# Gate rows as a stream, first values early, second values requested before the third keys

**Profile.** The page is one execution under the profiler, slowest core; times in us unless marked ns, Lnnn a source line. Parts: engine busy times, 40 slices in busy tenths (PEclk is TensorE's granted clock), DMA queues, the critical chain, the costliest instruction groups (busy, mean ns, idle before and its releaser), DMA issues.

```text
span 589.5 us, 11835 instructions
## 1 busy us (share of the span) xinstructions
PE 556.8 (94%) x4490; PEld 481.4 (82%) x4490; DVE 420.6 (71%) x884; ACT 249.9 (42%) x526; POOL 63.4 (11%) x160
## 2 busy tenths in 40 slices
PE   6999998899999989898999999989999999999993
PEld 4999997675765756666567899989999999999993
DVE  5774696478796876968629967987788888854432
ACT  5441422333140430404372164666777657743321
POOL 1000002612111221111100000011112111200000
PEclk9999999899999999899999999999999999999996
DMA  8799984879999999999994147045654444484402
GB/s 287 224 348 372 326 285 136 296 258 348 379 384 381 378 386 378 385 380 386 393 392 69 43 136 250 1 143 170 197 188 157 143 142 140 153 227 157 139 1 80
DMA packets 107835, 142.10 MB, mean 241 GB/s; under 512 B 13181, under 2 KB 70665, under 8 KB 107788
## 3 DMA queue, kind: packets, MB, share of 16 engines
q1 hardware_dynamic: 60124, 91.41, 44.3%
q10 hardware_dynamic: 46896, 47.71, 24.7%
q0 software_dynamic: 768, 2.36, 1.1%
HBM read 137.50 MB, written 6.32 MB: 244 GB/s over the span
## 4 chain that ended last, share of the span: by engine, by line
PE 64%; SPq 14%; DVE 12%; DMA 4%; issue 4%; ACT 2%; DVEq 0%; ACTq 0%
PE ps L654 11%; PE ps L656 11%; PE ps L655 11%; PE ps L623 7%; SPq L479 7%; SPq L470 4%; PE ps L992 4%; PE ps L994 4%; PE ps L993 4%; SPq L462 2%; DVE arena_k L1378 2%; PE ps L797 2%; PE ps L833 2%; DVE wlo L1677 2%; DMA arena_k<-in_cache_diff_k 1%
## 5 line engine op out<-in xcount | busy, mean ns | idle before, releaser
L654 PE MATMUL ps<-xhi,whi 128*128 128x288 f32 x288 | 85.3, 296 | 2.1 <-DVE wlo L1677 2.1
L655 PE MATMUL ps<-xlo,whi 128*128 128x288 f32 x288 | 85.0, 295 | 0.0
L656 PE MATMUL ps<-xhi,wlo 128*128 128x288 f32 x288 | 84.7, 294 | 0.0
L1378 DVE STREAM_TRANSPOSE arena_k<-arena_k 128x1024 f32<-128x1024 f32 x64 | 75.9, 1221 | 11.9 <-DMA arena_k<-in_cache_diff_k 11.9
L623 PE MATMUL ps<-hT,wbuf 128*128 128x288 f32 x256 | 68.8, 424 | 0.0
L623 PEld LDWEIGHTS ps<-hT,wbuf 128*128 128x128 f32 x256 | 49.2, 197 | 14.6 <-issue 1.6
L654 PEld LDWEIGHTS ps<-xhi,whi 128*128 128x128 f32 x288 | 54.0, 187 | 2.3 <-DVE wlo L1677 2.3
L654 PE MATMUL ps<-xhi,phi 128*128 128x288 f32 x184 | 54.7, 297 | 0.1
L655 PE MATMUL ps<-xlo,phi 128*128 128x288 f32 x184 | 54.3, 295 | 0.0
L656 PEld LDWEIGHTS ps<-xhi,wlo 128*128 128x128 f32 x288 | 54.2, 188 | 0.0
L656 PE MATMUL ps<-xhi,plo 128*128 128x288 f32 x184 | 54.1, 294 | 0.0
(11 more groups left out here) (268 smaller groups left out, 1243.4 us busy)
## 6 DMA issues: line engine op xcount, KB each, us to landing
arena_k<-in_cache_moba_k SPq DMA_DIRECT2D x64, 256.0 KB, 7.0
arena_k<-in_cache_diff_k SPq DMA_DIRECT2D x64, 256.0 KB, 8.4
wbuf<-in_w_up ACTq DMA_DIRECT2D x16, 1024.0 KB, 7.2
arena_v<-in_cache_moba_v SPq DMA_DIRECT2D x56, 256.0 KB, 8.5
arena_v<-in_cache_diff_v SPq DMA_DIRECT2D x56, 256.0 KB, 9.5
wbuf<-in_w_down ACTq DMA_DIRECT2D x8, 1408.0 KB, 6.2
wbuf<-in_w_in ACTq DMA_DIRECT2D x8, 1024.0 KB, 11.8
wbuf<-in_w_gate ACTq DMA_DIRECT2D x8, 1024.0 KB, 12.9
```

Source lines behind the costliest of these rows:

```text
L654: mm(ps[:, q, 0:TOK], high[:, k, :], xhi[:, k, :], start=(k == 0), stop=False)
L655: mm(ps[:, q, 0:TOK], high[:, k, :], xlo[:, k, :], start=False, stop=False)
L656: last = mm(ps[:, q, 0:TOK], low[:, k, :], xhi[:, k, :], start=False, stop=(k == DT - 1))
L1378: v.transpose(keys[:, g, :], keys[:, g, :]).then_inc(k_turned, 1)
```

**Starting point.**

| what | value |
|---|---|
| median of 3 executions | 592.79 us (590.39 to 593.02) |
| profiled execution: time, span | 591.32 us, 589.5 us |
| TensorE clock granted, mean share of full | 0.984 |
| busy share of the span: PE, VectorE, ScalarE, GpSimd | 94%, 71%, 42%, 11% |
| DMA: moved, mean rate | 142.10 MB, 241 GB/s |
| DMA rate in the slices from 147 to 295 us | 348 to 393 GB/s |
| chain that ended last: PE, SyncE's queue, VectorE, DMA | 64%, 14%, 12%, 4% |

**Task.**

```python
def moba_sample(q, k_new, v_new, pool_k, pool_v, page_table, bias_t):
    kfull = pool_k[page_table[:, :nbp * ppb]].reshape(DB, nbp, MOBA_BLOCK, H, Dh)
    ...
def diff_sample(q, k_new, v_new, pool_k, pool_v, page_table, bias_t, lam):
    kp = pool_k[page_table].reshape(DB, P, N_HEADS_B, 2, HEAD_DIM)
    vp = pool_v[page_table].reshape(DB, P, N_HEADS_B, 2 * HEAD_DIM)
    ...
def merge(h, oa, ob, w_gate, w_out_a, w_out_b, w_out):
    g = jax.nn.sigmoid((h @ w_gate).astype(F32)).astype(h.dtype)
    ga, gb = jnp.split(g, 2, axis=-1)
    return (ga * (oa @ w_out_a) + gb * (ob @ w_out_b)) @ w_out

def layer_forward(x, conv_prev, attend, ...):
    h = rmsnorm(x, nrm_a)
    qa, ka, va, qd, kd, vd = project(h, w_in_l)
    oa, ob = attend(qa, ka, va, qd, kd, vd)
    x = x + merge(h, oa, ob, w_gate_l, w_oa, w_ob, w_o)
    f, conv_new = conv_ffn(rmsnorm(x, nrm_f), conv_prev, w_up_l, cw, cb, w_dn)
    return x + f, ...
# y = rmsnorm(layer output, norm_final), for prompt and sample tokens
```

**Change tried.** The gate projection is issued by rows (one of a tile's 8 matmuls is a row) in portions of 1 to 8 between other work, and ends in the sixth pass of the loop instead of the seventh. TensorE multiplies the first sequence's values ahead of the loop, before the second gate tile, and SyncE asks for the second sequence's values before the third sequence's first keys. ScalarE's gate copies and the first two sigmoids change place to suit. At the end, the last squares go to the sum by a matmul of their own in place of an addition on VectorE, and a few operations change order.

```diff
+class Rows:
+    def take(self, n):
+        rows = range(self.done, min(self.done + n, 16 * DT))
+        self.done = rows.stop
+        return [divmod(r, DT) for r in rows]
@@ sync
                 load_k(1, half, later)
+            load_v(1, later)
             third = page_ids(2)
             load_k(2, 0, third)
             for b in range(1, DB):
                 ids, later = later, third
                 if b < LAST:
                     load_k(b + 1, 1, later)
-                load_v(b, ids)
+                if b > 1:
+                    load_v(b, ids)
                 if b + 2 < DB:
                     third = page_ids(b + 2)
                     load_k(b + 2, 0, third)
@@ tensor
-            def p_gate(m):
+            gate_rows = Rows()
+
+            def p_gate(n):
+                for m, k in gate_rows.take(n):
+                    if m == k == 0:
+                        pe.wait_ge(q_copied, 2)
+                    if k == 0:
+                        pe.wait_ge(w_in[m // 2 % 2], W_GATE + 16 * (m // 4 + 1))
+                        pe.wait_ge(in_taken, 4 + T_GATE + m)
+                    last = mm(ps[:, 7, 0:TOK], slot_gate(m // 2 % 2)[:, k, m % 2 * P:m % 2 * P + P], h[k],
+                              start=(k == 0), stop=(k == DT - 1))
+                    if k == DT - 1:
+                        last.then_inc(tile_ready, 1)
@@
-            p_gate(0)
+            p_gate(8)
             for u in range(1, 3):
                 p_first(u)
                 p_second(u)
+                if u == 1:
+                    s_sums(0, 0)
+                    for half in range(2):
+                        s_values(0, 0, half)
                 if u == 2:
                     s_keys(1, 0)
-                p_gate(u)
+                p_gate(8)
             for b in range(DB):
                 u, e = 3 + 2 * b, b % 2
                 if b < LAST:
                     s_keys(b + 1, 1)
                 p_first(u)
-                s_sums(b, e)
-                s_values(b, e, 0)
+                if b > 0:
+                    s_sums(b, e)
+                    s_values(b, e, 0)
                 if b < LAST:
                     s_stats(b + 1)
-                s_values(b, e, 1)
+                if b > 0:
+                    s_values(b, e, 1)
+                p_gate(4)
                 if b < LAST:
                     s_maxima(b + 1)
+                p_gate(4)
                 p_second(u)
-                p_gate(u)
+                p_gate(4)
                 p_first(u + 1)
+                p_gate(1)
                 s_turn_out(b)
+                p_gate(3)
                 if b + 2 < DB:
                     s_keys(b + 2, 0)
                 p_second(u + 1)
-                p_gate(u + 1)
+                p_gate(4)
@@
-            token_sums(sq[:, 0, :], y_added, y_summed)
+            pe.wait_ge(y_added, DT - 2)
+            pe.wait_ge(y_squared, DT)
+            for n in (0, 2, 1):
+                t0, cnt = TOKENS[n]
+                for part in (0, DT - 1):
+                    last = mm(ps[0:cnt, 7, n:n + 1], sq[:, part, t0:t0 + cnt], ones[:, 0:1],
+                              start=(n == 0 and part == 0), stop=(n == 1 and part > 0))
+            last.then_inc(y_summed, 1)
             turn_y(DT - 1)
@@ scalar
             for b in range(DB):
-                u, e = 3 + 2 * b, b % 2
+                u, e, m = 3 + 2 * b, b % 2, 3 + 5 * (b // 2) + 2 * (b % 2)
+                if b == LAST:
+                    act.wait_ge(in_taken, 4 + T_OA)
+                    open_gates(8, 12)
+                    open_gates(20, 24)
+                if e == 1:
+                    p_gate(m)
                 if b < LAST:
                     s_exp(b + 1, 1 - e)
+                if e == 0:
+                    p_gate(m)
                 p_half(u)
+                if e == 1:
+                    p_gate(m + 1)
                 if b < LAST:
                     shuffle(b + 1, 1 - e)
-                p_gate(u)
+                if e == 0:
+                    p_gate(m + 1)
                 p_half(u + 1)
-                p_gate(u + 1)
+                if e == 1:
+                    p_gate(m + 2)
...
+                if p == 15:
+                    square_y(6)
...
-            square_y(6)
             square_y(7)
@@ vector
+                if p == 15:
+                    add_y(5)
+                    add_y(6)
...
-            add_y(6)
-            add_y(7)
...
             dve.wait_ge(y_copied, 14)
+            v.tensor_scalar(ynat[:, 0, 0:7 * P], ynat[:, 0, 0:7 * P], yrr[:, 0:1], None, ALU.mult).then_inc(y_out[0], 1)
             dve.wait_ge(y_turned, DT)
...
             dve.sem_inc(y_scaled, 1)
-            v.tensor_scalar(ynat[:, 0, 0:7 * P], ynat[:, 0, 0:7 * P], yrr[:, 0:1], None, ALU.mult).then_inc(y_out[0], 1)
```

More of the change, by code:

```diff
@@ L122, in early, with __init__ @@
     return isinstance(c, int) and c < 2
+class Rows:
+    def __init__(self):
+        self.done = 0
+    def take(self, n):
+        rows = range(self.done, min(self.done + n, 16 * DT))
+        self.done = rows.stop
+        return [divmod(r, DT) for r in rows]
 class Tally:
@@ L1150, in _, with open_gates @@
                 p_gate(u)
+            def open_gates(m0, m1):
+                fn(gT[:, m0:m1, :], gT[:, m0:m1, :], ACT.Sigmoid).then_inc(gated, 1)
             for b in range(DB):
-                u, e = 3 + 2 * b, b % 2
+                u, e, m = 3 + 2 * b, b % 2, 3 + 5 * (b // 2) + 2 * (b % 2)
[5 more added lines that the diff above has]
+                    p_gate(m)
                 if b < LAST:
                     s_exp(b + 1, 1 - e)
+                if e == 0:
+                    p_gate(m)
                 p_half(u)
+                if e == 1:
+                    p_gate(m + 1)
                 if b < LAST:
                     shuffle(b + 1, 1 - e)
-                p_gate(u)
+                if e == 0:
+                    p_gate(m + 1)
                 p_half(u + 1)
-                p_gate(u + 1)
[L1161 to L1166, removed]
+                if e == 1:
+                    p_gate(m + 2)
             act.wait_ge(o_taken, 4 * DB)
@@ L1812, in _ @@
                     lower_down(p + 3)
-                if p >= 6 and p % 4 in (2, 3):
+                if 6 <= p < 15 and p % 4 in (2, 3):
                     add_y(p // 4 * 2 - 2 + p % 2)
-            add_y(6)
-            add_y(7)
             own(v.memset(ysum[:, 2:3], 1.0))
```

**Estimate beforehand.** The cache's page transfers were taken to bound the kernel between 105 and 300 us. Transfers +2 us, gates -0.3 and the end -0.8 summed to about +1 us: 593.8 us, between 588 and 598.5 us.

**Outcome.** The edit cost 1.3% of the run time.

The changed kernel takes 598.74 us (597.62 to 600.2) against 591.59 us for the kernel before, run beside it: a ratio of 1.013, with a 95% interval of 1.0078 to 1.0183. It is slower by about 7 us, where +1 us was forecast, and the time lies just above the range. The profiled execution has a span of 597.3 us, 7.8 us more than before.

The account below looks back on a forecast made before the run.

Parts of the forecast that it names:

- +2 us for the transfers: DMA queue during attention: old hole filled, later hole opened, nearly cancelling; transfers afterwards run about 2 us later.
- -0.3 us for the gates: After attention: gates that are out of the seventh pass save perhaps 0.3 us.
- -0.8 us for the new end: Kernel end: one addition of three and its wait leave the chain, less a longer matmul, 0.8 us saved.
- the hole at 120 to 140 us: Transfers from 120 to 135 us: some 5 us unused; asking sooner for the second values fills about 4 us.
- The new hole: Transfers after about 152.5 us: second values gone before the fourth keys' request at about 157.5 us, some 6 us empty.
- The fourth keys' request: SyncE's queue: request moves from 152.5 to about 157.5 us, behind the scoring of the third keys' first half.
- from there the queue is saturated in both kernels, and the gates' new places cost nothing: Rest of attention after the new hole: transfers saturated in both kernels, so moving the gates costs nothing.

**Why the forecast missed.**

The forecast was +1 us, from +2 us for the transfers, -0.3 us for the gates and -0.8 us for the new end. Measured were +7 us.

The change is slow for two causes of about equal size. The first values now stand on TensorE ahead of the second keys' scoring. And the gate rows are denser, 20 in a pass of the loop instead of 16, so that the passes wait for TensorE, and they end before attention does. Without the reordering of values and keys, the rows and the new end took 596.60 against 590.30 us (ratio 1.0102, 1.0076 to 1.0128); the reordering alone took 596.23 against 590.30 us (1.0095, 1.0057 to 1.0132). In the profiles they put the end of attention off by 3.8 and 4.0 us, and the change as a whole by 7.7 us.

**The first values' place.** They are about 5 us of matmuls (3.64 us, 1.03 us and the sums). Before, they lay in the first pass, behind the second keys' scoring and ahead of a small matmul for which VectorE must first find the maxima of the scores. Now they stand ahead of that scoring, on the path of every later request. Moved alone, with all else as before, they took the kernel from 590.90 to 594.77 us (ratio 1.0056, 1.0031 to 1.008). In that run's profile the second half of the second keys is scored 3.5 us later (136.78 against 133.32 us). At the maxima 1.1 us of this is left, since the values no longer stand there; but in their old place TensorE now pauses for 1.28 and 1.11 us, its granted clock over 140 to 160 us is 0.83 instead of 1.00, the gate tile behind takes 6.18 us instead of 4.15, and the third keys are scored 4.3 us late. So 3.2 of the 4.3 us come behind the place that was left empty, at the lower clock. The earlier request does not repay this: where both moved, the hole that the transfers had at 120 to 140 us was filled, and a new one opened 25 us later.

**The step "+2 us for the transfers" had the right mechanism and was too small.** The forecast gave the filling of the hole at 120 to 140 us about 4 us, and 4.3 us were measured (346 GB/s instead of 263, at 385 GB/s). The new hole was put at 6 us and was 7.3 us, so 3.0 us were lost instead of 2. The fourth keys' request was put at 157.5 us and came at 157.41, but by two misses that cancel: the scoring ahead of it came at 155.25 us instead of about 154, and the request followed that by 2.2 us instead of 3.5. Left out was that the third keys now land behind 4 MB of values: VectorE waits 2.38 us for their first page. The Trainium skill, "DMA: Bandwidth & Descriptors", section "Queues, rings and completion order", says that on each engine descriptors are consumed in the order of the ring. The runs agree: with the reordering alone, a key request 3.9 us sooner, behind the same values, left the wait for the page at 2.94 us (2.55 us before).

**The step "from there the queue is saturated in both kernels, and the gates' new places cost nothing" failed.** The rates do stay at about 380 GB/s from 180 to 280 us in both kernels (before, 378 to 393 GB/s in the slices from 147 to 295 us; the 348 of the table belongs to the slice ahead of them). But the step took this to mean that the transfers set the pace, whatever TensorE does in between, and it gave the four more rows in a pass, 2.1 us of TensorE, no price. In the changed kernel TensorE pauses for 0.8 us in all from 160 to 260 us, instead of 6.9 us, and the chain that ended last runs through its matmuls from 144 to 270 us, where before it ran through SyncE's queue from 162 to 247 us. When the third keys' second half is scored, the changed kernel is 4.4 us late (160.54 against 156.14 us), and at the last keys 5.4 us, more than the 3.0 us of lost transfers. With the reordering alone it is 6.7 us late at the same point and makes up 2.6 us until the last keys, to 4.0 us. With the rows and the new end alone the last keys are 1.5 us late. No run spread the rows over the passes in another way, so how much of this their number and how much each of their places costs was not separated. Moving the maxima's matmul ahead of four rows in every pass won hardly anything in these passes, 0.3 of 123.3 us, and made the kernel slower still, 604.45 against 590.30 us: in the first pass TensorE then pauses for 3.94 us, and the next gate tile takes 6.95 us.

**The step "gates out of the seventh pass save perhaps 0.3 us" had the wrong sign: it cost 2.3 us.** The forecast took the last gate tile for work in the way. It stood in a wait, and it kept the engine's clock: without it TensorE idles for 3.60 us, the granted clock is 0.53 over the next 5 us, the lower of the two levels (1.2 against 2.4 GHz) for nearly all of it, and the last values take 4.76 us instead of 3.64. Stand-in matmuls, whose results nobody reads, where the last three tiles had been brought the stretch from the last keys to the first output projection from 24.9 us back to 22.6, with the last keys as late as before them. By the times alone the stand-ins are not clear of noise (ratio 1.011 to the kernel before, beside 1.013 for the change). The Trainium skill, "TensorE: Matmul & The Clock Gate", section "HAM oscillation — how this bites in real kernels", describes this loss for a kernel that waits for transfers, where the engine starts slowed again after each wait; the trace agrees, with a wait for VectorE.

**The new end was forecast right,** -0.8 us, and measured at -1.2 us from the last square to the last output request. A further 1.5 us was lost in the up-projection, which the forecast did not have. There all nine profiles show the same pause of TensorE of 2.1 us. Behind it the clock stayed at 1.00 in four of them, that of the kernel before and that with stand-ins among them, and fell in five, that of the changed kernel among them, to between 0.66 and 0.81 in the lowest stretch of 5 us; why it falls in one execution and not in another was not settled.

So the changed kernel's profile is longer by 5.4 us at the last keys, 2.3 us behind them and 1.5 us in the up-projection, less 1.2 us at the end: 8.0 us, against 7.8 us between the spans.

**What to carry to other kernels.**

Before work is moved ahead "as soon as its input is there", look at what it did where it stood: matmuls that fill another engine's wait cost little there, and cost their full length ahead of the step that frees the next buffer. A hole in the transfers that is closed by asking for something sooner opens again later if the next request depends on a chain that is now longer; compare the requests' times, not only the bytes. A high transfer rate does not say that the other engines have time to spare: add up the pauses of the engine that gets more work in a pass. And the last filler work of a stage should not end before the stage does, because the engine's clock goes with it.

**What the runs showed of the hardware.**

- The first gate tile of 16 instructions, after the same pauses of TensorE ahead of it (1.3 and 0.7 us), took 4.15 us (the changed kernel with stand-ins), 5.8 us (the changed kernel) and 7.10 us (before). Its length does not go with the change: it was 5.84 us in the kernel before with only the first values moved, and 7.14 us in the changed kernel with only SyncE's reading of page numbers moved. So 1.3 us of the changed kernel's lead at this point are the clock's.
- SyncE asked for a first half of keys 4.6 us after the end of the last values' request in the kernel before (147.87 to 152.48 us), though the keys were scored free at 150.9 us: the reading of eight page numbers stands between. With the reading moved ahead of the second values' request, the third keys' request in the changed kernel followed that one by 0.2 us instead of 4.6. It gained nothing: attention ended 2.5 us later there, and with the reordering alone, where the same was done, 0.2 us sooner.
- Stand-in matmuls whose results nobody reads, eight of them in the stretch from the last keys to the first output projection and 16 before it, made that stretch 2.3 us shorter.
